# Attention units cut into halves of four heads, with three one-bank score buffers and three projection banks

### What does this kernel compute?

```python
def encoder_layer(x, p, norm_w, w_in, ...):
    h = rms_norm(x, norm_w)                                   # x: (b, 2048, 1024)
    q_a, k_a, v_a, g_a, q_b, k_b, v_b, g_b = split(h @ w_in)  # 512 128 128 512 512 512 512 512
    q_a = partial_rope(rms_norm(q_a, q_norm_a), pos)          # 8 heads of 64
    k_a = partial_rope(rms_norm(k_a, k_norm_a), pos)          # 2 kv heads
    o_a = windowed_gqa_sink(q_a, k_a, v_a, sink_a) * silu(g_a)   # |q - k| <= 128
    q_b = rms_norm(q_b, q_norm_b); k_b = rms_norm(k_b, k_norm_b)
    o_b = neighbourhood_attn(q_b, k_b, v_b, rpb_b) * silu(g_b)   # 8 heads, 8 rows x 16 columns of a 64-wide grid
    x = x + concat(o_a, o_b) @ w_out
    return x + (p @ w_ple) * sigmoid(x @ w_ple_gate)
```

### Which lines change?

Each unit becomes two half units of four heads. ps_s goes from two buffers of 1024 columns to three of 512, PT from three slots of 1024 to five of 512, and ps_mm from two to three banks. Half units of B compute two heads in one matmul of 256 columns instead of one head in 128. A half's product with V follows its score by 4 half units (before: 3 units), and units yields after every second half unit. The setup of the bias tables uses two score banks in place of one buffer.

```diff
--- before.py
+++ after.py
@@ -198,14 +198,14 @@
         Kt = sb("Kt", [128, KR, 5, 128], BF16)
         Vr = sb("Vr", [128, KR, 10, 65], BF16)
         Gr = sb("Gr", [128, QR, D], BF16)
-        ps_mm = es.enter_context(nc.psum_tensor("ps_mm", [128, 2, 512], F32))
-        ps_s = es.enter_context(nc.psum_tensor("ps_s", [128, 2, 1024], F32))
+        ps_mm = es.enter_context(nc.psum_tensor("ps_mm", [128, 3, 512], F32))
+        ps_s = es.enter_context(nc.psum_tensor("ps_s", [128, 3, 512], F32))
         ps_o = es.enter_context(nc.psum_tensor("ps_o", [128, 2, 512], F32))
 
         mmc = [0]
 
         def mm_bank():
-            b = mmc[0] % 2
+            b = mmc[0] % 3
             mmc[0] += 1
             return b
 
@@ -286,11 +286,11 @@
                                Gt[qp * 64:(qp + 1) * 64, :, kp * 64:(kp + 1) * 64],
                                bass.AP(pd, drow * 128, [[1, 64], [15 * 128, 8], [1, 64]]), serialize=False)
                 for half in range(2):
-                    sc.pe_group(['Gt', 'j2'], [('pss', 0)], [
-                        (lambda e, h=h: e.matmul(ps_s[:, 0, h * 128:(h + 1) * 128], lhsT=Gt[:, h, :], rhs=j2[:],
+                    sc.pe_group(['Gt', 'j2'], [('pss', half)], [
+                        (lambda e, h=h: e.matmul(ps_s[:, h // 4, (h % 4) * 128:(h % 4 + 1) * 128], lhsT=Gt[:, h, :], rhs=j2[:],
                                                  start=True, stop=True)) for h in range(half * 4, half * 4 + 4)])
-                sc.op('act', [('pss', 0)], ['ebf'], lambda e: e.activation(
-                    out=ebf[:].rearrange("p h q -> p (h q)"), in_=ps_s[:, 0, :], func=AF.Exp))
+                sc.op('act', [('pss', 0), ('pss', 1)], ['ebf'], lambda e: e.activation(
+                    out=ebf[:].rearrange("p h q -> p (h q)"), in_=ps_s[:, 0:2, :].rearrange("p b c -> p (b c)"), func=AF.Exp))
                 sc.op('dve', ['ebf', 'cmask'], ['EB'], lambda e, vi=vi: e.tensor_tensor(
                     out=EB[:, vi, :, :], in0=ebf[:], in1=cmask[:].unsqueeze(1).to_broadcast([128, 8, 128]), op=ALU.mult))
                 for kp in range(2):
@@ -314,7 +314,7 @@
         stx = sb("stx", [128, 8], F32)
         sth = sb("sth", [128, 3, 16], F32)
         den = sb("den", [128, 2, 8], F32)
-        PT = sb("PT", [128, 3, 1024], BF16)
+        PT = sb("PT", [128, 5, 512], BF16)
         x1b = sb("x1b", [128, D], BF16)
         mix = sb("mix", [128, D], BF16)
         mT = sb("mT", [128, 8, 128], BF16)
@@ -505,88 +505,82 @@
             base = (g // NT) * NT
             qs = g % QR
             rslot = g % 2
-            xrs = xr[:, rslot, :]
             sc.dma('sp', 'pt%d' % rslot, [], [('pt', rslot)], pt[:, rslot, :], pa_t)
-            units = []
-            for b in (t - 1, t, t + 1):
-                if 0 <= b < NT:
-                    units.append(('A', b, None if b == t else (0 if b < t else 1)))
-            nA = len(units)
-            for (uu, var) in _b_tiles(t):
-                units.append(('B', uu, VARIANTS.index(var)))
-            nU = len(units)
+            hu = []
+            blocks = [b for b in (t - 1, t, t + 1) if 0 <= b < NT]
+            for bi, b in enumerate(blocks):
+                for half in range(2):
+                    hu.append(('A', b, None if b == t else (0 if b < t else 1), half, bi == 0, bi == len(blocks) - 1))
+            nA = len(hu)
+            tiles = _b_tiles(t)
+            for ui, (uu, var) in enumerate(tiles):
+                for half in range(2):
+                    hu.append(('B', uu, VARIANTS.index(var), half, ui == 0, ui == len(tiles) - 1))
+            n = len(hu)
             regs = {}
             pts = {}
 
             def emit_S(i):
-                kind, kt, _ = units[i]
-                reg = sreg[0] % 2
+                kind, kt, _, half, _, _ = hu[i]
+                bank = sreg[0] % 3
                 sreg[0] += 1
-                regs[i] = reg
+                regs[i] = bank
                 ks = (base + kt) % KR
                 if kind == 'A':
-                    sc.pe_group([('K', ks), ('Qz', qs)], [('pss', reg)], [
-                        (lambda e, kv=kv: e.matmul(ps_s[:, reg, kv * 512:(kv + 1) * 512], lhsT=Kt[:, ks, 0, :],
-                                                   rhs=Qz[:, qs, 4 * kv:4 * kv + 4, :].rearrange("p h t -> p (h t)"),
-                                                   start=True, stop=True)) for kv in range(2)])
+                    sc.pe_group([('K', ks), ('Qz', qs)], [('pss', bank)], [
+                        lambda e: e.matmul(ps_s[:, bank, :], lhsT=Kt[:, ks, 0, :],
+                                           rhs=Qz[:, qs, 4 * half:4 * half + 4, :].rearrange("p h t -> p (h t)"),
+                                           start=True, stop=True)])
                 else:
-                    for half in range(2):
-                        sc.pe_group([('K', ks), ('Qz', qs)], [('pss', reg)], [
-                            (lambda e, h=h: e.matmul(ps_s[:, reg, h * 128:(h + 1) * 128], lhsT=Kt[:, ks, 1 + h // 2, :],
-                                                     rhs=Qz[:, qs, 8 + h, :], start=True, stop=True))
-                            for h in range(half * 4, half * 4 + 4)])
+                    sc.pe_group([('K', ks), ('Qz', qs)], [('pss', bank)], [
+                        (lambda e, pr=pr: e.matmul(ps_s[:, bank, pr * 256:(pr + 1) * 256], lhsT=Kt[:, ks, 1 + half * 2 + pr, :],
+                                                   rhs=Qz[:, qs, 8 + 4 * half + 2 * pr:8 + 4 * half + 2 * pr + 2, :].rearrange("p h t -> p (h t)"),
+                                                   start=True, stop=True)) for pr in range(2)])
 
             def emit_E(i):
-                kind, kt, aux = units[i]
-                reg = regs[i]
-                r = rot[0] % 3
+                kind, kt, aux, half, _, _ = hu[i]
+                bank = regs[i]
+                r = rot[0] % 5
                 rot[0] += 1
                 pts[i] = r
+                sc.op('act', [('pss', bank)], [('PT', r)], lambda e: e.activation(
+                    out=PT[:, r, :], in_=ps_s[:, bank, :], func=AF.Exp, scale=0.125))
                 if kind == 'A':
-                    sc.op('act', [('pss', reg)], [('PT', r)], lambda e: e.activation(
-                        out=PT[:, r, :], in_=ps_s[:, reg, :], func=AF.Exp, scale=0.125))
                     if aux is not None:
                         sc.op('dve', [('PT', r), 'maskA'], [('PT', r)], lambda e: e.tensor_tensor(
                             out=PT[:, r, :].rearrange("p (h q) -> p h q", q=128),
                             in0=PT[:, r, :].rearrange("p (h q) -> p h q", q=128),
-                            in1=maskA[:, aux:aux + 1, :].to_broadcast([128, 8, 128]), op=ALU.mult))
+                            in1=maskA[:, aux:aux + 1, :].to_broadcast([128, 4, 128]), op=ALU.mult))
                 else:
-                    sc.op('act', [('pss', reg)], [('PT', r)], lambda e: e.activation(
-                        out=PT[:, r, :], in_=ps_s[:, reg, :], func=AF.Exp, scale=0.125))
                     sc.op('dve', [('PT', r), 'EB'], [('PT', r)], lambda e: e.tensor_tensor(
-                        out=PT[:, r, :], in0=PT[:, r, :], in1=EB[:, aux, :, :].rearrange("p h q -> p (h q)"), op=ALU.mult))
+                        out=PT[:, r, :], in0=PT[:, r, :],
+                        in1=EB[:, aux, 4 * half:4 * half + 4, :].rearrange("p h q -> p (h q)"), op=ALU.mult))
 
             def emit_PV(i):
-                kind, kt, _ = units[i]
+                kind, kt, _, half, first, last = hu[i]
                 r = pts[i]
                 ks = (base + kt) % KR
-                if kind == 'A':
-                    first, last = (i == 0), (i == nA - 1)
-                    sc.pe_group([('PT', r), ('V', ks)], ['pso'], [
-                        (lambda e, h=h: e.matmul(ps_o[:, h // 4, (h % 4) * 65:(h % 4) * 65 + 65],
-                                                 lhsT=PT[:, r, h * 128:(h + 1) * 128], rhs=Vr[:, ks, h // 4, :],
-                                                 start=(first and h % 4 == 0), stop=last,
-                                                 skip_group_check=True)) for h in range(8)])
-                else:
-                    first, last = (i == nA), (i == nU - 1)
-                    sc.pe_group([('PT', r), ('V', ks)], ['pso'], [
-                        (lambda e, h=h: e.matmul(ps_o[:, h // 4, (h % 4) * 65:(h % 4) * 65 + 65],
-                                                 lhsT=PT[:, r, h * 128:(h + 1) * 128], rhs=Vr[:, ks, 2 + h, :],
-                                                 start=(first and h % 4 == 0), stop=last,
-                                                 skip_group_check=True)) for h in range(8)])
-
+                sc.pe_group([('PT', r), ('V', ks)], ['pso'], [
+                    (lambda e, hl=hl: e.matmul(ps_o[:, half, hl * 65:hl * 65 + 65],
+                                               lhsT=PT[:, r, hl * 128:(hl + 1) * 128],
```

(20 more changed lines are left out.)

### Where does the old version spend its time?

One profiled execution on the slowest core, in us unless ns is written; L12 is line 12 of the kernel. 1 busy time (PEld: TensorE's weight loads), 2 busy tenths in 40 slices (PEclk: granted clock), 3 DMA queues, 4 the chain that ended last, 5 costly groups with the idle time before them and its releaser, 6 DMA issues.

```text
span 3963.2 us, 58692 instructions; the slowest of 8 cores (3951.1 to 3963.2 us)
## 1 busy us (share of the span) xinstructions
PE 2536.9 (64%) x19644; PEld 1425.4 (36%) x19644; DVE 1957.4 (49%) x3519; ACT 1925.5 (49%) x3151; POOL 493.5 (12%) x732
## 2 busy tenths in 40 slices
PE   0136766666676666667666666776666667666666
PEld 0122333333333333333333333433333333333333
DVE  1013555555555555555555555555555555555554
ACT  2114555545555455555555555555554555455543
POOL 1001111111111111111111111111111111111110
PEclk9857988888888888888888888988888888888887
DMA  5311011111111111111111111111111111111110
GB/s 172 91 36 35 29 42 35 35 41 35 35 47 39 37 35 35 35 47 41 36 35 41 42 35 38 38 44 39 35 40 36 35 36 47 41 35 35 35 37 35
DMA packets 76148, 168.56 MB, mean 43 GB/s; under 512 B 30934, under 2 KB 41806, under 8 KB 74830
## 3 DMA queue, kind: packets, MB, share of 16 engines
q1 hardware_dynamic: 75854, 164.82, 12.5%
HBM read 122.79 MB, written 42.00 MB: 42 GB/s over the span
## 4 chain that ended last, share of the span: by engine, by line
PE 34%; DVE 25%; ACT 23%; issue 11%; DMA 5%; DVEq 1%; ACTq 1%; SPq 0%; POOL 0%; POOLq 0%
PE ps_mm L380 13%; PE ps_mm L612 8%; ACT PT L554 4%; PE ps_mm L332 4%; DVE sth L387 4%; PE ps_mm L628 4%; ACT sq L386 3%; DVE otmp L497 3%; DMA Gt<-pd_scratch 3%; ACT sq L632 2%; ACT sq L633 2%; ACT sq L630 2%; ACT sq L453 2%; PE ps_s L529 2%; PE ps_o L573 2%
## 5 line engine op out<-in xcount | busy, mean ns | idle before, releaser
L380 PE MATMUL ps_mm<-Wg,xT 128*128 128x512 bf16 (+1 forms) x5120 | 1043.8, 352 | 171.0 <-ACT sq L630 139.9
L380 PEld LDWEIGHTS ps_mm<-Wg,xT 128*128 128x128 bf16 x5120 | 441.8, 101 | 590.4 <-issue 235.8
L573 PE MATMUL ps_o<-Vr,PT 128*128 128x65 bf16 x3040 | 175.5, 205 | 442.4 <-DVE PT L556 313.1
L556 DVE TENSOR_TENSOR PT<-PT,EB 128x1024 bf16<-128x1024 bf16 x380 | 295.5, 778 | 318.8 <-ACT PT L554 318.8
L554 ACT ACTIVATE PT<-ps_s 128x1024 bf16<-128x1024 f32 x380 | 383.7, 1011 | 8.8 <-DVE mix L500 4.8
L628 PE MATMUL ps_mm<-Wgt,mT 128*128 128x512 bf16 x1280 | 303.4, 380 | 130.0 <-DVE mT L621 111.7
L612 PE MATMUL ps_mm<-Wo,mT 128*128 128x512 bf16 x1280 | 360.7, 432 | 0.7 <-DVE mT L602 0.7
L573 PEld LDWEIGHTS ps_o<-Vr,PT 128*128 128x128 bf16 x3040 | 145.0, 105 | 502.4 <-issue 480.6
L638 DVE TENSOR_TENSOR sq<-ps_mm,sq 128x512 f32<-128x512 f32 x160 | 110.7, 692 | 356.7 <-ACT sq L633 356.7
L459 POOL TENSOR_TENSOR Gr<-uB,sq 128x512 bf16<-128x512 f32 x80 | 101.1, 1263 | 1388.5 <-ACT sq L458 1388.5
L535 PE MATMUL ps_s<-Qz,Kt 128*128 128x128 bf16 x3040 | 234.9, 221 | 41.0 <-ACT PT L554 40.8
(11 more groups left out here) (91 smaller groups left out, 3954.3 us busy)
## 6 DMA issues: line engine op xcount, KB each, us to landing
xt<-xp SPq DMA_DIRECT2D x64, 512.0 KB, 3.3
xr<-xp SPq DMA_DIRECT2D x64, 512.0 KB, 3.6
yp<-xr SPq DMA_DIRECT2D x64, 512.0 KB, 2.7
wst<-w_in SPq DMA_DIRECT2D x8, 1664.0 KB, 8.2
pt<-pp SPq DMA_DIRECT2D x64, 128.0 KB, 3.4
xt<-xs SPq DMA_DIRECT2D x16, 512.0 KB, 3.4
xr<-xs SPq DMA_DIRECT2D x16, 512.0 KB, 3.4
ys<-xr SPq DMA_DIRECT2D x16, 512.0 KB, 2.7
```

Of the source, the lines that this page charges most:

```text
L380: (lambda e, kc=kc: e.matmul(ps_mm[:, bank, 0:w], lhsT=xT[:, kc, :], rhs=Wg[:, kc, c0:c0 + w], start=(kc == 0), stop=(kc == 7))) for kc in ...
L556: sc.op('dve', [('PT', r), 'EB'], [('PT', r)], lambda e: e.tensor_tensor(out=PT[:, r, :], in0=PT[:, r, :], in1=EB[:, aux, :, :].rearrange( ...
L573: (lambda e, h=h: e.matmul(ps_o[:, h // 4, (h % 4) * 65:(h % 4) * 65 + 65], lhsT=PT[:, r, h * 128:(h + 1) * 128], rhs=Vr[:, ks, 2 + h, :], ...
```

### What were the times without the change?

| | |
|---|---|
| median of 3 runs | 3963.82 us (3962.74 to 4125.16) |
| profiled execution, its own time | 3964.22 us |
| span of the slowest core in it | 3963.2 us |
| PE matmuls busy | 2536.9 us (64%) |
| PE weight loads busy | 1425.4 us (36%) |
| DVE busy | 1957.4 us (49%) |
| ACT busy | 1925.5 us (49%) |
| chain that ended last | PE 34%, DVE 25%, ACT 23%, issue 11%, DMA 5% |
| granted TensorE clock, mean | 0.863 |

### What was expected?

No engine is full; a chain of waits between PE, ACT and DVE in emitted order bounds the tile loop. 4.2 - 0.9 - 0.3 + 0.3 = 3.3 us, taken as 2.8, over 80 tiles 224 us: 4185 us, range 4075 to 4290.

### Did it help?

Slower: a run takes 15.1% more time than it did.

| | before | after |
|---|---|---|
| median, us | 3961.78 | 4559.08 (4555.3 to 4570.06, 8 runs) |
| ratio to before, 95% interval | | 1.1511 (1.1498 to 1.1524) |
| profiled execution, its own time, us | 3964.22 | 4558.81 |
| granted TensorE clock, mean | 0.863 | 0.787 |
| an interior tile, us | 45.5 to 47.4 | 54.6 |

The change costs 597 us, 7.5 us a tile.

A forecast was written before the change was run, and what follows sets the result against it.

The forecast's parts named there:

- slack: End of the sum: the terms gave 3.3 us a tile, taken as 2.8 since later slack would swallow some.
- The first B product moved up: Tile's end on PE: the V projection waits for otmp, and the following projections start 4.2 us later, nearly all reaching the end.
- The third bank: ps_mm: it removes PE's wait for L630, 139.9 us in all, but that wait lies inside the new, longer one.
- What the halves give back: Multiply overlapping the next exponential, shorter last multiply and product: about 0.9 us a tile back; fewer B weight loads 0.3 more.
- fewer weight loads: Half units of B on PE: fewer B weight loads give 0.3 us a tile back.
- The cost of additional instructions on ACT: Exponentials, 2 x 590 against 1011 ns: 103 us of ACT in all, perhaps a quarter, 0.3 us a tile, on the path.
- The prediction's way to a faster kernel: o_finish early enough that PE hardly waits, third bank's 139.9 us off: about 3825 us; chance of over 2% faster 0.06.

### Why was the prediction right in direction and far too small?

The measured loss is 597 us; 224 were forecast. It has three parts, by the cores of the undisturbed or faster die: cutting the units into halves, with two ps_mm banks and the first B product behind the V projection as before, 3955 to 4050 us (95); the third ps_mm bank on top of it, to 4278 us (228); bringing every product back from 5 to 4 half units behind its score (and PT from 6 to 5 slots), which puts the first B product into the step of o_finish, ahead of the V projection, to 4554 us (276). So the main cause is the product moved up (276 us here, 213 to 367 by other edits), and the third bank comes close behind (228 us here, 197 and 204 in other schedules). In the terms of the forecast, 336 us (4.2 a tile) stood for the first, nothing for the bank, and the halves were to give 72 back, with 40 more taken off for slack.

- **The first B product moved up: right.** The prediction said that o_finish and the first B product would be emitted without a yield between them, so that PE must wait for otmp (the division that empties ps_o) before the V projection. It does, for 6.70 us in the traced tile, and the projections behind it start 4.64 us later relative to otmp; 4.2 us was forecast. Moved up alone in the kernel of before, the product cost 367 us. In the halved kernel the order was put back in two ways. With the product 5 half units behind its score the gain was 276 us with three banks (4278 against 4554) and 300 with two (4050 against 4350); this also gives every other product more distance. With the yield alone moved by one half unit it was 220 and 213 us (4334 and 4137), and that way has a cost of its own at the end of a tile.

- **The third bank: the step that failed.** The prediction gave the removed bank wait (139.9 us before the change) no value, since it lay inside the new, longer one, and put no cost against the bank either. The bank cost 228 us, and 197 and 204 us in two other schedules (4137 to 4334, 4350 to 4554 us). It takes the wait away, but what PE does next still hangs on ACT and DVE. In the halved kernel with the order put back, the wait for the bank fell from 137.6 us to nothing, and the scores of B waited 175 us more for ACT and the tail's gate matmuls 57 us more for their input. So PE's idle time gathers ahead of two large groups. In one tile with two banks the tail's gate matmuls followed 1.43 us of idle time and took 1.89 us at a granted clock of 1.00; with three they followed 2.22 us and took 3.56 us, with 0.57 over that stretch. The 16 projection matmuls behind the B product went from 2.33 to 4.01 us. Over the whole trace of one core the projections and the gate matmuls took 181 us longer (1023.5 to 1145.4 and 301.9 to 361.2), and the span 221. No run changed the clock and left the waits as they were, so that the loss goes by way of the clock is read from these traces; that the bank causes it is shown by three pairs of runs. The Trainium skill, "TensorE: Matmul & The Clock Gate", Part 1, What's actually happening, says that "the default state is throttled, and activity releases the throttle"; the rows fit the second half, a matmul group almost twice as long at the lower level behind less work, and none here shows which state is the default. The idle time just before a group doesn't decide alone: with two banks the 16 matmuls ran at 1.00 right behind a wait of 2.58 us, and with three nearly every gate group followed 2.2 us of idle time, but only half of them were slow.

- **What the halves give back: mis-sized.** 0.9 us a tile was forecast from overlapping the multiply with the next exponential and from a shorter last multiply, and 0.3 from fewer weight loads. From the start of ACT's first gate exponential (L453) to the transposes of mix the tile took 12.93 us after and 12.50 before: a loss of 0.4. The last unit's two half multiplies took 1.69 us together, the whole one 1.00, both beside a multiply of POOL (1.26 us): the halves start earlier, and POOL's runs on for 0.88 us beside them, for 0.44 beside the whole one. At other places of a tile they took 0.75 against 0.69 us. The Trainium skill, "GPSIMD Engine Reference", Specifications, has the SBUF interfaces shared with VectorE, with contention for DVE instructions with two SBUF inputs; that fits both rows, but no run here took POOL's multiply away. What the fewer weight loads gave was not measured by itself.

- **The cost of additional instructions on ACT: too large.** 103 us were forecast from 590 ns an exponential; back to back, two halves took 1.07 us against 1.01, and ACT's busy time rose by 63 us.

- **The halving itself.** It costs 95 us where 72 were to come back, and no run split it. Between one core of the kernel before (3963.2 us) and one of the halved kernel with banks and order as before (4047.7 us), PE is busy for 36 us more (2536.9 and 2573.0) and idle for 48 more, at a granted clock that is higher (0.863 and 0.878). The output projection's matmuls (the Wo group) stand out: a mean of 496 ns against 432, over 1280 of them 69 us (429.6 against 360.7), against which the other projections took 34 us less. The last two half multiplies of a tile took 0.7 us more than the whole one, of which an earlier start takes back 0.4. Why the Wo group is at the lower level for longer stays open.

The prediction's way to a faster kernel, that the third bank's 139.9 us would come off, had the wrong sign: the wait was gone, and the time rose.

### What carries over to other kernels?

In a kernel with several generators on in-order engines, look for a product that must wait for another engine's answer to something emitted in the same step, and keep a yield with other work between the two. When a buffer is added so that a wait goes away, look at the granted clock of the groups behind the wait: if the next work hangs on other engines anyway, the idle time only moves. Here it moved to ahead of large matmul groups, which then ran slower, and the kernel lost 197 to 228 us. A change of several parts is best judged part by part: the third bank looked like the safe part and cost about as much as the change of order.

### What did the runs show of the hardware that was not expected?

- The same 16 projection matmuls take 2.33 us at a granted clock of 1.00 and 4.01 us where the stretch has 0.56. Which of the two it was went with the place of a 1.71 us wait ahead of the V projection, one group earlier. On the same work PE's busy time was 2573.0 us with two banks and 2746.0 with three, on core 1 of each.
- Two exponentials of 128x512 back to back take 1.07 us, less than twice the 0.59 us of one; beside the 1.01 us of one 128x1024, a split back to back costs 0.06 us.
- Two bf16 multiplies of 128x512 on DVE in a row usually take 0.75 us; beside a running POOL multiply a pair took 1.69 us, waiting included.
